# Layer ends of a streaming encoder step: square sums, factor order and store order changed

### What does this kernel compute?

```python
def _rms(x, g):
    xf = x.astype(jnp.float32)
    y = xf * lax.rsqrt(jnp.mean(xf * xf, axis=-1, keepdims=True) + EPS)
    return (y * g.astype(jnp.float32)).astype(x.dtype)
...
    xn = _modulate(_rms(x, g_ffn1), ada[:, 0], ada[:, 1])
    x = x + 0.5 * ada[:, 2][:, None] * _swiglu(xn, w_ffn1_gate, w_ffn1_up, w_ffn1_down)
    xn = _modulate(_rms(x, g_mix), ada[:, 3], ada[:, 4])
    m, new_buf, h_last, v_state = _mixer(xn, ...)
    x = x + ada[:, 5][:, None] * m
    xn = _modulate(_rms(x, g_ffn2), ada[:, 6], ada[:, 7])
    x = x + 0.5 * ada[:, 8][:, None] * _swiglu(xn, w_ffn2_gate, w_ffn2_up, w_ffn2_down)
...
    return _modulate(_rms(x, g_final), ada[:, 0], ada[:, 1])     # y_prompt, y_sample
```

### What does the change do?

- First layer: six of the late squares, (0,5), (0,7), (1,5), (1,7), (1,4) and (1,6), go to TensorE's sums directly instead of through additions on VectorE; the squares of the second half come in another order, and ScalarE takes them in two pairs. The update V1 moves from behind the first half's normalised blocks to before the first one. The second half's sums move one block k ahead in the list of TensorE, and its factor is spread five steps earlier.
- Second layer: VectorE takes the sample factor's reciprocal before the updates X0 and X1, and the additions 10 and 11 after them.
- Stores: the first four row tiles are issued before the four state outputs, and the other five after them.

```diff
--- before.py
+++ after.py
@@ -108,8 +108,8 @@
 
 
 TAIL_SQUARES = [(c, k, False) for k in range(KH) for c in range(2)]
-FFN1_SQUARES = TAIL_SQUARES + [(0, 4, False), (0, 6, False), (0, 5, False), (0, 7, False),
-                               (1, 5, False), (1, 4, False), (1, 6, False), (1, 7, False)]
+FFN1_SQUARES = TAIL_SQUARES + [(0, 4, False), (0, 6, False), (0, 5, True), (0, 7, True),
+                               (1, 5, True), (1, 7, True), (1, 4, True), (1, 6, True)]
 FFN2_SQUARES = TAIL_SQUARES + [(1, 5, True), (1, 7, True), (0, 4, False), (0, 6, False), (0, 5, True), (0, 7, True),
                                (1, 4, True), (1, 6, True)]
 SQUARES = ([(c, k, False) for c in range(2) for k in range(KT)],
@@ -130,7 +130,7 @@
 
 
 
-LAST_UPDATES = ("W0 W1 F0 F1 V0 X0 X1 Y0 Y1 Z0 Z1 S0 S1 V1".split(),
+LAST_UPDATES = ("W0 W1 F0 F1 V0 X0 X1 Y0 Y1 V1 Z0 Z1 S0 S1".split(),
                 "Y0 Y1 S0 S1 V0 W0 W1 V1 F0 F1 X0 X1 Z0 Z1".split())
 
 FIRST_EVENTS = {e: n for n, e in enumerate(itertools.chain(
@@ -999,6 +999,16 @@
             sp.dma_start(x_dram[:, 6:8, PH:TOK], x[:, 6:8, PH:TOK]).then_inc(x_spilled_late, 16)
             ffn(1)
 
+            def store_rows(t):
+                if t == NT - 1:
+                    sp.wait_ge(yrow_act, 2)
+                else:
+                    sp.wait_ge(yrow_dve, 2 * t + 2)
+                dst = (outs["y_prompt"].rearrange("b s d -> (b s) d")[t * P:(t + 1) * P, :] if t < NT - 1
+                       else outs["y_sample"].rearrange("b s d -> (b s) d"))
+                sp.dma_start(dst, yrow[:, t, :]).then_inc(y_stored, 16)
+            for t in range(4):
+                store_rows(t)
             sp.wait_ge(tail_ready, 2)
             sp.dma_start(outs["rglru_prompt"].rearrange("o b d -> (o b) d"), tailrow[0:1, :]).then_inc(state_stored, 16)
             sp.dma_start(outs["rglru_sample"].rearrange("o b d -> (o b) d"), tailrow[1:NSEQ, :])\
@@ -1007,14 +1017,8 @@
               .then_inc(state_stored, 16)
             sp.dma_start(outs["conv_sample"].rearrange("o b w d -> (o b w) d"), tailrow[NSEQ + HIST:TAIL, :])\
               .then_inc(state_stored, 16)
-            for n, t in enumerate((0, 1, 2, 3, NT - 1, 4, 5, 6, 7)):
-                if t == NT - 1:
-                    sp.wait_ge(yrow_act, 2)
-                else:
-                    sp.wait_ge(yrow_dve, 2 * t + 2)
-                dst = (outs["y_prompt"].rearrange("b s d -> (b s) d")[t * P:(t + 1) * P, :] if t < NT - 1
-                       else outs["y_sample"].rearrange("b s d -> (b s) d"))
-                sp.dma_start(dst, yrow[:, t, :]).then_inc(y_stored, 16)
+            for t in (NT - 1, 4, 5, 6, 7):
+                store_rows(t)
             sp.wait_ge(state_stored, 16 * 4)
             sp.wait_ge(y_stored, 16 * NT)
 
@@ -1521,7 +1525,7 @@
                         act.wait_ge(ffn_mm, done(f, ALL - 1, EVENTS))
                     normalised(0, k)
                     if k == 1:
-                        squares(i, 12, 13)
+                        squares(i, 12, 14)
                     elif k == 2:
                         squares_of_samples(i)
                     elif k == 3:
@@ -1530,9 +1534,8 @@
                         root(i, 2)
                         v_split(3, E_P4[1])
                     elif k == 6:
-                        squares(i, 13, 15)
+                        squares(i, 14, 16)
                         factor_copy(1, 2)
-                squares(i, 15, 16)
                 root(i, 1)
 
                 nc.scalar.activation(nstd[:, 13:14], epst[:, 0:1], ACT.Gelu_apprx_tanh)
@@ -2247,13 +2250,13 @@
                         add_squares(1, 9, 10)
                         x_part(0)
                         x_part(1)
-                        add_squares(1, 10, 12)
                         unit_lo(dve, f, g, 14)
                         unit_lo(dve, f, g, 15)
                         y_part(0)
                         y_part(1)
                         reciprocal(1, 0)
                         v_split(0, E_K1[1])
+                        v_part(1)
                         normalised(0, 0)
                         normalised(0, 1)
                         z_part(0)
@@ -2271,10 +2274,7 @@
                         s_part(1)
                         v_split(3, E_P3[1])
                         normalised(0, 7)
-                        v_part(1)
-                        add_squares(1, 12, 15)
                         normalised(0, 8)
-                        add_squares(1, 15, 16)
                         tmp = n_sqs[1][:, :, :]
                         samples_modulated(1, x2[:, :, SEQ:TOK], tmp, tmp, False)
                         reciprocal(1, 1)
@@ -2311,11 +2311,10 @@
                         f_part(0)
                         f_part(1)
                         add_squares(3, 6, 8)
-                        add_squares(3, 10, 11)
+                        reciprocal(3, 2)
                         x_part(0)
                         x_part(1)
-                        add_squares(3, 11, 12)
-                        reciprocal(3, 2)
+                        add_squares(3, 10, 12)
                         tmp = n_sqs[1][:, :, :]
                         samples_modulated(3, x2[:, :, SEQ:TOK], tmp, tmp, False)
                         z_part(0)
@@ -3217,14 +3216,13 @@
                 for t in ((0, 2, 3, 1) if k == 0 else range(4)):
                     if k == 0 and t == 1:
                         pe.wait_ge(x_written, last_update(0, "Z0"))
-                    if k == KT - 1 and t == 2:
+                    if k == 6 and t == 1:
                         spread(1, 1)
                     v_step(0, t, k)
                 if k == 3:
                     sample_sums(1)
                 elif k == 5:
                     spread(1, 2)
-                elif k == 6:
                     half_sums(1, 1)
 
             pe.wait_ge(x_written, last_update(0, "Z1"))
```

### Where does the old version spend its time?

The page is one execution under the profiler, slowest core; times in us unless marked ns, Lnnn a source line. Parts: engine busy times, 40 slices in busy tenths (PEclk is TensorE's granted clock), DMA queues, the critical chain, the costliest instruction groups (busy, mean ns, idle before and its releaser), DMA issues.

```text
span 2485.5 us, 31914 instructions
## 1 busy us (share of the span) xinstructions
PE 2405.7 (97%) x11469; PEld 2029.7 (82%) x11469; DVE 1674.5 (67%) x2660; ACT 1053.8 (42%) x1825; POOL 147.5 (6%) x186
## 2 busy tenths in 40 slices
PE   7899999999899999999999999999999999989997
PEld 3577777777788877999999999997777788878886
DVE  4977767766666785656666665569677667656666
ACT  3454545444333353433443334245444444433334
POOL 3000000000000000000111110000000000000000
PEclk9899999999999999999999999999999999999998
DMA  9254554555876433312221213414545543497642
GB/s 358 72 170 153 181 175 149 165 188 195 321 266 229 136 127 105 130 54 63 63 63 55 62 38 116 159 56 134 170 145 168 174 139 121 166 355 267 228 136 79
DMA packets 245520, 381.03 MB, mean 153 GB/s; under 512 B 16657, under 2 KB 158153, under 8 KB 243990
## 3 DMA queue, kind: packets, MB, share of 16 engines
q1 hardware_dynamic: 232702, 345.15, 40.1%
q0 software_dynamic: 10240, 33.56, 4.8%
q10 hardware_dynamic: 2456, 0.75, 0.1%
HBM read 262.93 MB, written 116.47 MB: 153 GB/s over the span
## 4 chain that ended last, share of the span: by engine, by line
PE 81%; DVE 9%; DMA 4%; issue 3%; ACT 2%; SPq 1%; DVEq 0%; ACTq 0%
PE bank L514 23%; PE bank L515 23%; PE bank L516 23%; PE bank L2877 2%; PE bank L2880 2%; PE bank L2879 2%; DMA wraw<-in_w_ffn_down 2%; DVE u_lo L606 2%; DMA h_dram<-stage_lo 1%; PE bank L2895 1%; PE bank L2897 1%; DVE wraw L633 1%; DVE x L2185 1%; PE bank L2788 1%; DMA w_ada_sb<-in_w_ada 1%
## 5 line engine op out<-in xcount | busy, mean ns | idle before, releaser
L606 DVE TENSOR_TENSOR u_lo<-wraw,u_hi 128x512 fp32r<-128x512 f32 (+2 forms) x532 | 317.1, 617 | 277.8 <-ACT u_hi L600 274.8
L514 PE MATMUL bank<-ops,u_hi 128*128 128x512 f32 x1232 | 487.4, 396 | 3.9 <-issue 2.0
L515 PE MATMUL bank<-ops,u_hi 128*128 128x512 f32 x1232 | 484.7, 393 | 0.0
L516 PE MATMUL bank<-ops,u_lo 128*128 128x512 f32 x1232 | 483.3, 392 | 0.0
L600 ACT ACTIVATE u_hi<-wraw 128x512 fp32r<-128x512 f32 (+2 forms) x532 | 287.1, 567 | 249.5 <-PE bank L516 152.9
L514 PE MATMUL bank<-xn_hi,w_hi 128*128 128x384 f32 x1104 | 370.7, 336 | 5.2 <-ACT ww L1640 2.0
L515 PE MATMUL bank<-xn_lo,w_hi 128*128 128x384 f32 x1104 | 369.5, 335 | 0.0
L516 PE MATMUL bank<-xn_hi,w_lo 128*128 128x384 f32 x1104 | 369.4, 335 | 0.0
L514 PEld LDWEIGHTS bank<-ops,u_hi 128*128 128x128 f32 x1232 | 233.8, 190 | 67.1 <-issue 5.9
L516 PEld LDWEIGHTS bank<-ops,u_lo 128*128 128x128 f32 x1232 | 233.7, 190 | 50.4
L515 PEld LDWEIGHTS bank<-ops,u_hi 128*128 128x128 f32 x1232 | 233.8, 190 | 49.0
(11 more groups left out here) (325 smaller groups left out, 4243.3 us busy)
## 6 DMA issues: line engine op xcount, KB each, us to landing
h_dram<-stage_hi SPq DMA_DIRECT2D x154, 256.0 KB, 2.5
h_dram<-stage_lo SPq DMA_DIRECT2D x154, 256.0 KB, 2.8
ada_raw<-in_w_ada POOLq DMA_DIRECT2D x96, 256.0 KB, 3.2
raw<-in_w_in SPq DMA_DIRECT2D x48, 512.0 KB, 4.7
wraw<-in_w_ffn_gate SPq DMA_DIRECT2D x44, 512.0 KB, 4.0
wraw<-in_w_ffn_up SPq DMA_DIRECT2D x44, 512.0 KB, 4.8
wraw<-in_w_ffn_down SPq DMA_DIRECT2D x48, 384.0 KB, 5.3
x<-x_dram SPq DMA_DIRECT2D x6, 2304.0 KB, 11.9
```

What stands on the lines that cost most here:

```text
L514: nc.tensor.matmul(out, hi, mov_hi, start=first, stop=False, skip_group_check=True)
L515: nc.tensor.matmul(out, hi, mov_lo, start=False, stop=False, skip_group_check=True)
L516: return nc.tensor.matmul(out, lo, mov_hi, start=False, stop=last, skip_group_check=True)
L606: nc.vector.tensor_tensor(unit(u_lo, f, g, u, n), unit_source(u, n), unit(u_hi, f, g, u, n).bitcast(F32), ALU.subtract).then_inc(u_lo_read ...
```

### What were the times without the change?

| | |
|---|---|
| time, median of 3 runs | 2484.96 us (2484.96 to 2490.06) |
| the profiled execution: its time, its span | 2487.25 us, 2485.5 us |
| granted TensorE clock, mean | 0.983 |
| TensorE busy | 2405.7 us (97%) |
| VectorE busy | 1674.5 us (67%) |
| ScalarE busy | 1053.8 us (42%) |
| chain that ended last, by engine | PE 81%, DVE 9%, DMA 4%, issue 3%, ACT 2% |

### Faster or slower?

The edit hardly moved the run time (-0.25%).

The changed kernel takes 2479.80 us (median of 11 runs, 2476.17 to 2482.32) against 2485.0 us (11 runs, 2483.12 to 2490.83): a ratio of 0.9975, 95% interval 0.9966 to 0.9983, so 6.2 us less (4.2 to 8.4). The profiled execution has a span of 2477.8 us at a mean granted clock of 0.986.

The account below looks back on a forecast made before the run. The prediction took the kernel as bound by TensorE (97% busy), with the change acting on short chains at both layers' ends and on the DMA-bound final stores. It summed 4.0 + 2.3 - 0.5 = 5.8 us to 2479.2 us, between 2476.0 and 2482.5 us.

Parts of the forecast that it names:

- The stores: Final stores: four row tiles issued ahead, three transfers run while TensorE turns blocks, last store leaves with last rows; 4.0 us less.
- The sample factor's reciprocal ahead of two updates and two additions: Second layer's end: TensorE's 2.36 us wait for the reciprocal goes and all later work moves with it; 2.3 us less.
- The first layer's part: First layer's end: 24 one-column matmuls (2.9 us) come to TensorE against shorter waits and a sooner update; loss of 0.5 us.
- The lower clock in the first layer's end: Denser one-column matmuls lower the granted clock there and keep it low in the second layer's end, giving back 2 us at each.
- the way to no gain: Rival: stores save 2 us, not 4, and lower clock gives back 2 us at both layers' ends: 2485.2 us; 0.07 within 0.2%.
- both good terms: The final stores' new order, 4.0 us less, and the second layer's earlier reciprocal, 2.3 us less.
- the miscounted term: First layer's end: 24 one-column matmuls on TensorE at 0.12 us each, 2.9 us, within a counted loss of 0.5 us.

### Why was the prediction right, and which of its terms was wrong?

The kernel became 6.2 us faster by the ratio (4.2 to 8.4) and 5.2 us by the medians, 2479.80 us, where 2479.2 us had been forecast, between 2476.0 and 2482.5. **The main cause is the order of the final stores.** With the store order alone changed the kernel took 2479.94 us against 2483.32 us, 4.5 us less by the ratio (1.7 to 7.2) and 3.4 us by the medians. In the traces of all five kernels with the new order the span ends 4.2 to 4.4 us after VectorE's last rows; in all three with the old order it ends 9.1 to 9.2 us after them.

- *The stores were to give 4.0 us, since three of nine transfers would run while TensorE still turns blocks.* Right in mechanism, a little small: 4.9 us in the traces. The last store left 4.5 us behind the last rows and now leaves 0.4 us behind them; the span had ended 4.6 us after that last issue, with other stores still under way, and ends 3.9 us after it now (2473.90 to 2477.8 us), so both the backlog and the last landing shrank. The transfers were the limit of the old order and no longer are: 512 KB stores then followed each other every 1.26 us, about 415 GB/s, and between 2475.5 and 2480.9 us the 16 DMA engines were busy throughout at 407 GB/s. For comparison, the Trainium skill (DMA: Bandwidth & Descriptors, Bandwidth) gives 425 GB/s for a 16 MB load by a single core, the other direction; the rate of this trace is near it.
- *The sample factor's reciprocal ahead of two updates and two additions was to give 2.3 us.* Borne out: with that order alone the kernel took 2481.26 us against 2483.32 us, 2.2 us less (0 to 4.5), and added to the new store order it lowered the median by 4.7 us (2475.24 against 2479.94 us). TensorE's wait for the reciprocal stands in all three traces with the old order (2.4 to 2.7 us) and in none of the five with the new one. The interval of the times alone would allow no gain; the wait in the traces is what shows the cause. In the changed kernel the last rows came 28.0 us after the start of the samples' sums instead of 31.0 us. The 3.0 us are more than the wait, because TensorE also spent less of that stretch at the lower clock (granted clock 0.82 instead of 0.78).
- *The first layer's part was to lose 0.5 us, with six tiles of squares summed over the partitions by one-column matmuls on TensorE instead of being added on VectorE: this was the step that failed.* Alone it cost 3.0 us (0.7 to 5.2; 2486.93 us against 2483.32 us), and leaving it out of the changed kernel gave 2475.24 us instead of 2479.80 us (8.7 us less than before instead of 6.2, intervals overlapping). The forecast counted 24 one-column matmuls of 0.12 us, 2.9 us. That figure came from 16 records (a record is one entry of TensorE's in the trace) which are 8 matmuls: a float32 matmul of one column stands in the trace as two records of 0.115 us. So the six tiles add 48 records, 5.5 us, 32 of them in one stretch. Counting the records of one known call, eight for a tile with four columns, would have shown it. With 5.5 us in place of 2.9 us the same sum gives a loss of 3.1 us, and the whole forecast 2481.8 us. That this loss is close to the 3.0 us measured is luck as well, since the sum leaves out both the lower clock and the return described below.
- *The lower clock in the first layer's end was named only as the way to no gain.* It came in part: behind the second half's sums, now 40 records in one stretch (the 32 new ones and 8 for the tile of added squares), the granted clock between 920 and 927 us was 0.58, against 1.00 before, so mostly the 1.2 GHz level. The four groups of three products there, with the spread of the factor among them, took 5.6 us instead of 3.3. From the last product ahead of the first sums to the first product of the mixer's second token half the changed kernel takes 43.2 us, and the kernel before 36.8 us. The trace's terms are 4.5 us for the longer sums of the second half, 2.3 us for the clock and 0.9 us ahead of the first normalised product, less 1.1 us for the wait that went: 6.6 us, where the two places differ by 6.4 us. The clock did not stay low into the second layer (0.99 to 1.00 between 1735 and 2440 us), and both good terms held, so the kernel as a whole still gained.
- *Why the time grew by 3 us and not by 6.4.* TensorE is busy nearly without a break behind this place, so a delay should stay. It did in part: from the last product ahead of the first sums to the second layer's sums of the samples it is 1556.7 to 1559.1 us in the four traces with the old first-layer end, and 1559.5 to 1561.8 us in the three whose second token half comes 6 to 8 us later: 3.0 us more on average, as in the times. The kernels whose first layer ends early all meet a wait of TensorE of 1.8 to 1.9 us at 1931 us, behind a slow store of the hidden rows, and the late ones don't; between 1735 and 1936 us the changed kernel goes from 4.6 us behind the kernel before to 1.0 us behind it, and in the kernel before a stretch of 3.6 us at the lower clock (granted clock 0.53) stands right behind its wait, as in one more of the four. That the delay and the missing wait go together is shown in eight traces, four of each kind; why the stores are slow at that place is open. The rest came back in small steps at places where one kernel or the other had a stretch at the lower clock.

The forecast thus hit the time with one term too small and one too favourable, and that it came within 0.6 us is in part luck. The parts alone give 4.5 + 2.2 - 3.0 = 3.7 us and the whole 6.2 us, within the intervals. That the whole gave more than the parts' sum isn't resolved by these runs.

Two things were tried against the first layer's loss. With the second half's four squares added on VectorE again the kernel took 2473.77 us against 2484.44 us, 9.9 us less than before the change (6.5 to 13.4), though TensorE then waited 1.3 us for the additions and the clock fell all the same. With the one-column sums split into two stretches it took 2480.38 us against 2484.44 us and the clock fell twice. So splitting the sums bought nothing, and taking 32 records off TensorE bought 3.5 us in the trace (from the first normalised product to the second token half, 28.9 us against 32.4 us) and 3.7 us in the ratios, with intervals that still touch. This is the direct test of the miscounted term: without these records the kernel is as fast as with the whole first layer's part left out (9.9 and 8.7 us less than before the change). The Trainium skill (TensorE: Matmul & The Clock Gate, What's actually happening) puts it thus: "the default state is throttled, and activity releases the throttle." The traces agree for waits: behind the 1.9 us wait at 1931 us in the kernel before, the granted clock was 0.53 for 3.6 us. And they show more: in the changed kernel TensorE was recorded busy for 6.00 of 6.00 us from 914 to 920 us, most of it the 40 records, and the clock fell to 0.92 in that stretch and 0.58 in the next.

### What carries over to other kernels?

At the end of a kernel look at the gap from the last computed rows to the end of the span: if it is more than one store's landing, stores wait for each other, and whatever is ready early must go out ahead of small outputs that come late. Moving additions from VectorE to one-column matmuls of TensorE did not pay here, where TensorE is busy nearly without a break; where it is the engine that bounds the stage, count the records of one such call in the trace first, and add the cost of the lower clock behind them. A delay seen at one place of the trace is not the change in time: compare again at the far end, and against more than one other kernel.

### What did the hardware show that was not expected?

- A float32 one-column matmul with a 128 x 128 operand is two records, 0.115 us apart at the higher clock: 16 records in 1.84 to 1.95 us, 40 in 5.3 us with the clock falling at their end. Not every such stretch brings the clock down: the 16 records at 907.54 us in the kernel before, between full products, left it at 1.00.
- The stretch from the samples' sums to the last rows takes 25 to 34 us in kernels with nearly the same instructions, and goes with the granted clock. Windows over this stretch, first with the store order alone changed, then with the store order and the second layer's order changed:

```profile
2442.30:2476.80 34.50, 29.39 (x173) 27.75 (x173) 22.46 (x33) 14.30 (x27) 0.00 (x0) 0.70 0.27 107
```
```profile
2444.10:2469.20 25.10, 22.62 (x173) 21.43 (x173) 22.08 (x33) 14.54 (x27) 0.00 (x0) 0.93 0.38 147
```

One wait of about 2.5 us is the difference that the order of work makes; the other 7 us go with the clock (0.70 against 0.93). So a single trace's tail says little of a change of 2 us, while the gap behind the last rows, which has no matmul in it, repeats to 0.2 us.
